# A two-layer hybrid decoder on one core: activations split ahead of a weight piece, and small work moved at the seam and in the tail

### Which function is being tuned?

```python
# x: (1, 256, 1024) float32
h = rmsnorm(x, norm_mix[0]);  x = x + diff_attention(h, ...)           # 8 heads
h = rmsnorm(x, norm_ffn[0]);  x = x + swiglu(h, ffn_w_gate, ffn_w_up, ffn_w_down)   # 2816 wide
h = rmsnorm(x, norm_mix[1]);  x = x + rglru_block(h, ...)              # 1280 wide
h = rmsnorm(x, norm_ffn[1]);  x = x + moe_swiglu(h, router, wg, wu, wd)
out = rmsnorm(x, norm_final)

def moe_swiglu(t, router, wg, wu, wd):       # 8 experts, each 1024 x 3584
    top_v, top_i = top_k(t @ router, 2)
    gates = softmax(top_v)
    comb = sum(one_hot(top_i) * gates)
    for e in range(8):
        out = out + comb[:, e] * ((silu(t @ wg[e]) * (t @ wu[e])) @ wd[e])
```

### What does the change do?

All arithmetic stays the same, except that three matmuls more run whose result nobody reads (`keep_warm`). What moves:

- In every expert pass, the split of the third block's activations goes ahead of weight piece 34 on ScalarE and on VectorE.
- In the first pass, the three blocks of bookkeeping for further passes (`further_pass`) go from behind pieces 25, 26 and 27 to behind pieces 19, 27 and 32.
- The scaling of the full rows (`hn` by `rstd`) goes from ahead of the first pass into it, behind pieces 6 and 7; a one-element SiLU stands in its place.
- At the seam between the recurrent block and the experts, additions to the residual go ahead of a low half of a weight piece, `h_low(0)` goes behind the routing, two matmuls for the slots' roots go from ahead of the first pass into it, and one high half goes ahead of two small copies.
- In the tail, the last pass's down products come in another order, as do ScalarE's squares.

```diff
@@ scalar engine
             y_high(2)
+            hi_upto(P_OUT + 4)
             y_high(3)
             y_high(4)
-            hi_upto(P_OUT + 4)
...
             hi_upto(P_MOE + HR - 1)
-            act.wait_ge(h_lo_ok, 3)
-            for b in range(NB):
+            nc.scalar.activation(warm[:, 2:3], nt[:, 0:1], ACT.Silu)
+
+            def full_row(b):
+                act.wait_ge(h_lo_ok, 3)
                 nc.scalar.activation(hn[:, b, :], hn[:, b, :], ACT.Copy, scale=rstd[:, b:b + 1]).then_inc(hn_ready, 1)
...
                 silu(0)
-                hi_run(6, 11)
+                for b in range(NB):
+                    hi_run(6 + b, 6 + b)
+                    if isinstance(p, int):
+                        full_row(b)
+                hi_run(8, 11)
...
                 silu(3)
+                eT_split_hi(2)
                 hi_run(34, 34)
-                eT_split_hi(2)
...
-            for half in range(2):
+            def y_high_rows(half):
...
+            y_high_rows(0)
+            out_squares(0, 0)
+            y_high_rows(1)
+            out_squares(0, 1)
+            out_squares(1, 0)
+            out_squares(1, 1)
@@ vector engine
-            lo_upto(P_MOE)
+            lo_upto(P_MOE - 1)
             dve.wait_ge(sum_ps, 5)
             add_to_x(2, 0, 0)
...
-            h_low(0)
+            lo_upto(P_MOE)
             dve.wait_ge(piece_used, P_MOE)
             add_to_x(5, 1, 1)
...
             variance(3)
+            h_low(0)
             h_low(1)
...
-            dve.wait_ge(sroot_ps, 1)
-            V.tensor_copy(slot_root, ps[:, D0 + 1, 0:1]).then_inc(sroot_ok, 1)
...
             lo_upto(P_MOE + HR - 1)
+            dve.wait_ge(sroot_ps, 1)
+            V.tensor_copy(slot_root, ps[:, D0 + 1, 0:1]).then_inc(sroot_ok, 1)
...
-                lo_run(18, 22)
+                lo_run(18, 19)
+                if first:
+                    further_pass(0)
+                lo_run(20, 22)
...
-                for j in range(25, 28):
-                    lo(j)
-                    if first and j - 25 < XP:
-                        further_pass(j - 25)
-                lo_run(28, 34)
+                lo_run(25, 27)
+                if first:
+                    further_pass(1)
+                lo_run(28, 32)
+                if first:
+                    further_pass(2)
+                lo_run(33, 33)
                 eT_split_lo(2)
-                lo_run(35, 36)
+                lo_run(34, 36)
@@ tensor engine
-            keep_warm(0, 4)
+            keep_warm(0, 6)
...
-            keep_warm(0, 2)
+            keep_warm(0, 3)
...
-            pe.wait_ge(rstd_ok, 4)
-            for b in range(NB):
-                ins = T.matmul(ps[:, D0 + 1, 0:1], onehot[:, b, :].bitcast(F32), rstd[:, b:b + 1],
-                               start=b == 0, stop=b == NB - 1)
-            ins.then_inc(sroot_ps, 1)
...
                 columns("gate", 0, GB, True)
+                if first:
+                    pe.wait_ge(rstd_ok, 4)
+                    for b in range(NB):
+                        ins = T.matmul(ps[:, D0 + 1, 0:1], onehot[:, b, :].bitcast(F32), rstd[:, b:b + 1],
+                                       start=b == 0, stop=b == NB - 1)
+                    ins.then_inc(sroot_ps, 1)
                 columns("up", 0, UB)
...
-                    for q, half in ((0, 0), (1, 0), (2, 0), (0, 1), (3, 0), (1, 1)):
+                    for q, half in ((0, 0), (1, 0), (0, 1), (2, 0), (1, 1), (3, 0), (2, 1)):
                         down_last(q, half)
                     scatter(0)
-                    down_last(2, 1)
                     down_last(3, 1)
```

More of the change, by code:

```diff
@@ L874, in _, with out_squares @@
                                      scale=slot_cur[:, 1:2]).then_inc(ys_hi, 1)
-                for b in range(NB):
[L876 to L879, removed]
+            def out_squares(half, b):
+                o = slice(512 * half, 512 * half + 512)
+                act.wait_ge(sc_ok, NB * half + b + 1)
+                nc.scalar.activation(squares[:, b, o], xres[:, b, o], ACT.Square, scale=D ** -0.5,
+                                     accum_out=ss4[:, b, half:half + 1]).then_inc(sq_ready, 1)
+            y_high_rows(0)
[4 more added lines that the diff above has]
+            out_squares(1, 1)
             root(4)
```

### What does the profiler show before the change?

How to read it: one execution, slowest core, us unless ns; L and a number is a source line. 1 busy time by engine, 2 the same in 40 slices (tenths; PEclk the granted TensorE clock), 3 DMA queues, 4 the chain that set the end, 5 groups by cost and what they waited for, 6 DMA issues and landing times.

```text
span 1388.1 us, 18275 instructions
## 1 busy us (share of the span) xinstructions
PE 1370.2 (99%) x6798; PEld 1154.0 (83%) x6798; DVE 1121.4 (81%) x954; ACT 933.6 (67%) x739; POOL 67.1 (5%) x79
## 2 busy tenths in 40 slices
PE   9999999999999999999999999999999999999997
PEld 8988888899977878888888888888888888888885
DVE  6776554469978989898888989889898898988886
ACT  5755443355848767777777777777777686777764
POOL 4000000001210000000000000000000000000000
PEclk9999999999999999999999999999999999999999
DMA  9544655643478999999999999999999999999992
GB/s 313 180 142 161 220 195 192 233 153 102 173 281 336 390 368 359 393 407 347 389 388 361 372 388 410 340 393 386 360 376 386 410 334 385 401 354 380 387 363 94
DMA packets 147266, 437.39 MB, mean 315 GB/s; under 512 B 7241, under 2 KB 30402, under 8 KB 147218
## 3 DMA queue, kind: packets, MB, share of 16 engines
q1 hardware_dynamic: 143264, 424.44, 81.4%
q0 software_dynamic: 3600, 11.76, 2.9%
q10 hardware_dynamic: 354, 0.54, 0.1%
HBM read 428.83 MB, written 7.88 MB: 315 GB/s over the span
## 4 chain that ended last, share of the span: by engine, by line
PE 92%; DVE 5%; ACT 1%; issue 1%; DMA 1%; DVEq 0%; SPq 0%; ACTq 0%
PE ps L1518 86%; DVE w_lo L1387 2%; PE ps L1972 2%; ACT w_hi L517 1%; DVE w_lo L908 1%; PE ps L1809 1%; PE ps L2034 0%; DMA work<-in_moe_w_gate_dram 0%; PE ps L1604 0%; PE ps L1734 0%; DMA xres<-in_x_dram 0%; DVE split L1397 0%; PE ps L1842 0%; PE ps L1574 0%; DVE work L1223 0%
## 5 line engine op out<-in xcount | busy, mean ns | idle before, releaser
L517 ACT ACTIVATE w_hi<-w_ring 128x2048 fp32r<-128x2048 f32 (+1 forms) x258 | 487.3, 1902 | 168.7 <-PE ps L1518 159.9
L1387 DVE TENSOR_TENSOR w_lo<-w_ring,w_hi 128x2048 fp32r<-128x2048 f32 x191 | 434.1, 2289 | 70.2 <-ACT w_hi L517 70.1
L1518 PE MATMUL ps<-w_hi,xt_hi 128*128 128x512 f32 (+1 forms) x1152 | 450.0, 391 | 2.5 <-ACT work L828 1.8
L1518 PE MATMUL ps<-w_lo,xt_hi 128*128 128x512 f32 (+1 forms) x1152 | 445.5, 387 | 0.0
L1518 PE MATMUL ps<-w_hi,xt_lo 128*128 128x512 f32 (+1 forms) x1152 | 445.1, 386 | 0.0
L1518 PE MATMUL ps<-w_hi,split 128*128 128x512 f32 x1152 | 357.2, 391 | 1.7 <-DVE w_lo L1387 0.5
L517 ACT ACTIVATE w_hi<-work 128x2048 fp32r<-128x2048 f32 x144 | 275.3, 1918 | 116.3 <-PE ps L1518 113.3
L1387 DVE TENSOR_TENSOR w_lo<-work,w_hi 128x2048 fp32r<-128x2048 f32 x141 | 320.9, 2289 | 35.2 <-ACT w_hi L517 34.7
L1518 PEld LDWEIGHTS ps<-w_hi,split 128*128 128x128 f32 x1152 | 214.4, 188 | 49.5 <-issue 4.4
L1518 PEld LDWEIGHTS ps<-w_hi,xt_hi 128*128 128x128 f32 x1152 | 216.5, 188 | 46.7 <-ACT work L828 2.2
L1518 PEld LDWEIGHTS ps<-w_lo,xt_hi 128*128 128x128 f32 x1152 | 216.4, 188 | 44.3
(11 more groups left out here) (281 smaller groups left out, 690.2 us busy)
## 6 DMA issues: line engine op xcount, KB each, us to landing
w_ring<-in_moe_w_up_dram SPq DMA_DIRECT2D x72, 1024.0 KB, 8.4
w_ring<-in_moe_w_down_dram SPq DMA_DIRECT2D x72, 1024.0 KB, 6.7
work<-in_moe_w_gate_dram SPq DMA_DIRECT2D x64, 1024.0 KB, 7.9
w_ring<-in_moe_w_gate_dram SPq DMA_DIRECT2D x48, 1024.0 KB, 7.2
work<-in_moe_w_up_dram SPq DMA_DIRECT2D x40, 1024.0 KB, 7.7
work<-in_moe_w_down_dram SPq DMA_DIRECT2D x40, 1024.0 KB, 6.6
w_ring<-in_attn_w_qkv_dram SPq DMA_DIRECT2D x11, 1024.0 KB, 11.3
w_ring<-in_ffn_w_gate_dram SPq DMA_DIRECT2D x11, 1024.0 KB, 5.1
```

Of the source, the lines that this page charges most:

```text
L517: return nc.scalar.activation(out, in_, ACT.Copy)
L1387: V.tensor_tensor(w_lo[:, half_slot(n), :], land(n), w_hi[:, half_slot(n), :].bitcast(F32), ALU.subtract).then_inc(lo_ready, 1)
L1518: ins = T.matmul(acc, stationary, moving, start=start and k == 0, stop=stop and k == 2)
```

### What were the times without the change?

| what | before |
|---|---|
| time, median of 3 runs | 1391.66 us (1389.97 to 1393.56) |
| profiled execution, its own time | 1389.9 us |
| profiled execution, span | 1388.1 us |
| TensorE (PE) busy | 1370.2 us (99%) |
| VectorE (DVE) busy | 1121.4 us (81%) |
| ScalarE (ACT) busy | 933.6 us (67%) |
| chain that ended last | PE 92%, DVE 5%, ACT 1%, issue 1%, DMA 1% |
| data moved | 437.39 MB, mean 315 GB/s |

### What was expected?

TensorE was taken to bound the kernel where the change acts, so only places where it stands still could be won back. The gains summed to 6.0 us, giving 1385.7 us, between 1382.9 and 1388.8 us.

### What happened to the run time?

The kernel needs nearly the same time, 0.45% less.

The changed kernel takes 1384.88 us (median of 6 runs, 1384.74 to 1385.93), the kernel before 1391.81 us in the same comparison (6 runs, 1389.86 to 1393.56). The ratio is 0.9955, with a 95% interval of 0.9945 to 0.9965: faster by 6.9 us at the medians.

A forecast was written before the change was run, and what follows sets the result against it.

The forecast's parts named there:

- The seam's SiLU: Seam into the experts: moving full-row scaling and table load shortens TensorE's 1.8 us wait for the first SiLU; 1.1 us gained.
- The first pass's bookkeeping: First expert pass: three bookkeeping blocks close together on VectorE, once spread out, should fit into its slack; 1.5 us gained.
- The tail: Kernel's end: a half of the output is inserted ahead of a weight piece that came 0.7 us late; 0.7 us gained.
- The split in every pass: Third block of each pass: splitting activations before piece 34 removes about 0.38 us; 2.5 us over seven passes, first's 0.4 extra.
- piece 34 isn't pushed back: Slower case: early split delays piece 34 on ScalarE, TensorE waits 0.4 us in each of eight passes; 1395.5 us, slower 0.03.
- The residual additions: Seam: the residual sum ahead of a weight piece removes a 0.6 us wait; 0.2 us net after the low part's cost.
- The price of the low part: Routing chain on VectorE: the first low part of the normalized rows now sits there and lengthens it; 0.4 us taken off.

### Why was the prediction right, and where two of its terms were not?

**The outcome.** Faster was forecast, 1385.7 us with a range of 1382.9 to 1388.8 us; 1384.88 us was measured. What made the kernel faster is that TensorE, which was busy for 99% of the span in both profiles, no longer stands still, or stands still for a shorter time, in five kinds of places. Four were measured by putting one part of the change back into the changed kernel: with the scaling of the full rows back ahead of the first pass and the table load back ahead of its SiLU it took 1386.10 us (+1.22), with the bookkeeping back in one cluster 1386.07 us (+1.19), with the residual additions back behind the weight piece (and the first low part of the normalized rows back where it was) 1385.93 us (+1.05), with the split of the third block's activations back behind piece 34 1385.87 us (+0.99). That is 4.45 us. The fifth, the tail, comes from the traces alone: the stretch from the last pass's first transposes to the end shrank by 1.0 us. Of that, 0.2 us belong to the split, for with the split put back this stretch is 0.2 us longer; 0.8 us are left. Together 5.3 us, against 5.1 us between the two profiled spans and the 0.15 us that the profiled execution of the changed kernel lost ahead of its first 144 matmuls. There is no single large cause.

**The seam's SiLU: right.** The prediction counted 1.1 us of a wait of 1.8 us, because the low half of the next piece comes hardly earlier, behind the gate weights. The trace after shows a wait of 0.64 us for that low half at this place, and the part is worth 1.22 us.

**The first pass's bookkeeping: right, a little high.** Predicted 1.5 us, measured 1.19 us. With the three blocks together, TensorE waits 0.75 us at piece 28, and the pass takes 120.63 us instead of 119.54 us.

**The tail: right in size, from the wrong row.** Predicted 0.7 us, 0.8 us by the traces. The wait for a low half ahead of the last products is gone. But the prediction took its length from the longest of two waits, 0.7 us, and that one lies at piece 28 of the first pass (0.75 us), where the bookkeeping was already counted. The tail's wait is listed with 0.55 us (TensorE's timeline of the kernel before):

```profile
1366.05 0.39 PE L1518 MATMUL ps<-w_lo,split 128*128 128x512 f32 x1
1366.99 0.73 PE L1518 MATMUL ps<-w_hi,split 128*128 128x512 f32 x2 [0.55 <-DVE w_lo L1387]
1367.56 0.40 PE L1518 MATMUL ps<-w_lo,split 128*128 128x512 f32 x1
1367.79 0.62 PE L1518 MATMUL ps<-w_hi,split 128*128 128x512 f32 x2
1368.25 0.39 PE L1518 MATMUL ps<-w_lo,split 128*128 128x512 f32 x1
```

Its cost is higher than it is listed. Between the starts at 1366.05 and 1366.99 us lie 0.94 us where 0.23 us is usual, and the two matmuls behind the wait take 0.57 us to the next start instead of 0.46 us: 0.82 us in all, which is the tail's gain. The listed wait counts from the end of a matmul's record, 0.39 us behind its start, while undisturbed matmuls start every 0.23 us. So the term came out near by luck: a wait that was too long for this place stood in for a cost that the list shows too short.

**The split in every pass: the step failed in size.** The prediction counted "about 0.38 us" for each of seven passes behind the first and put them down as 2.5 us (seven times 0.38 us would be 2.7 us); it named 0.4 us more in the first pass. The loss of 0.38 us does go, and piece 34 isn't pushed back until TensorE waits for it: the 72 matmuls there run through in 16.35 us. But VectorE computes the low half of piece 36 before the fourth block's gated product. Once the matmuls run through, the transposes that need this product come up as it ends: in a middle pass they now begin 0.03 us late and take 1.09 us instead of 0.87 us. That gives back 0.25 us of 0.38 us, and six middle passes gained 0.81 us together when the split alone was moved; the first pass gained 0.1 us by it (119.54 us, and 119.64 us with the split put back). In all the part is worth 0.99 us and not the 2.5 us of the sum. The step that was left out is to ask, behind a removed wait, for the next place where the faster engine meets the slower one. Moving the product ahead of piece 36 wasn't tried.

**The residual additions: the step failed in size, the other way.** The prediction took the 0.6 us of one wait, took 0.4 us off for the low part that now sits in the routing chain, and kept 0.2 us; the part is worth 1.05 us. What was mis-sized is the wait. With the old order in the changed kernel it is 1.18 us long, and the eight transposes behind it take 1.09 us instead of 0.87 us: 1.4 us. In the kernel before, a wait of 0.34 us six microseconds earlier had already let VectorE catch up, so that 0.60 us were left to see; the transposes began at nearly the same time (401.59 and 401.55 us). That earlier wait went with a high half that moved up on ScalarE, which had no term of its own in the sum; moved up without the additions, it only makes the second wait longer. The price of the low part was about right: from the routing's selection to the first low half of the gathered rows VectorE takes 4.85 us in the changed kernel (410.64 to 415.49 us) and 4.50 us with the old order (411.89 to 416.39 us), 0.35 us more.

**The sum.** The two misses, 1.5 us too much and 0.85 us too little, partly cancel; with 0.3 us too much for the bookkeeping and 0.1 us too little each for the SiLU and the tail, 6.0 us were forecast and 5.3 us gained. The forecast took its 6.0 us off 1391.66 us, a median that isn't on the lowest level of the kernel before; off the lowest level, 1389.9 us, the same sum would have given 1383.9 us. That the measured time came so near is luck in good part: the sum was too large by 0.75 us, the time it was taken from too high by 1.8 us, and these partly cancel as well.

**Why the medians differ by more than the traces.** The kernel before doesn't have one time. Of its 32 runs in three comparisons 17 lie between 1389.67 and 1390.39 us and 15 between 1391.46 and 1393.70 us; where the clock was listed, the upper ones had a mean granted clock of 0.997 down to 0.993, and the lower ones nearly all 0.998. Four of the six runs beside the changed kernel's were upper ones, which makes 6.9 us out of 5.0 us between the lowest levels (1389.9 and 1384.9 us). None of the 28 runs of the changed kernel and of the four kernels with one part put back stands more than 1.4 us above the lowest of its kernel. Why is open. With the scaling of the full rows and the table load moved alone, one run of ten was an upper one, which points to the wait of 1.8 us at the first SiLU. But with these two put back into the changed kernel the wait is there again, 1.64 us long, and none of six runs rose more than 1.4 us above the lowest, though two had a mean clock of 0.996. Another candidate is the three extra matmuls. They stand in all of the steady kernels and not in the one with the rows moved alone, and at their place the trace of the kernel before lists two waits of TensorE that the trace after doesn't:

```profile
PE ps L1874 <- DVE sel L1316: 0.5, 1, 0.5
...
PE ps L1887 <- DVE split L1323: 0.4, 1, 0.4
```

No kernel tried them alone, and no profile caught an upper execution.

### What carries over to other kernels?

Where one engine bounds a loop, price a removed wait together with the next wait of the same engine in the same loop: here 0.38 us a pass was taken away and 0.25 us came back a few microseconds later. A wait in a trace is only the part of a lateness that earlier waits haven't hidden, so a part of a change can be worth more than the wait it removes, as well as less. And read what a wait of TensorE costs from the distances between starts: in the tail 0.55 us were listed and 0.82 us lost; at the split in every pass the chain showed 0.10 us and 0.38 us were lost. When a kernel's runs stand on levels, look at the granted clock of each run before comparing medians, and take the size of each part from kernels that stay on one level.

### What did the runs show of the hardware?

VectorE's subtraction of 128 x 1024 numbers took quite different times at its two places. In the kernel before, from its timeline (VectorE, then GpSimd):

```profile
405.33 1.90 DVE L1288 TENSOR_TENSOR split<-hn,split 128x1024 fp32r<-128x1024 f32 x1 [0.53 <-ACT split L517]
```

```profile
404.88 1.27 POOL L472 TENSOR_TENSOR hn<-xres,gain 128x512 f32<-128x512 f32 x1 [0.81 <-DVE xres L1013]
```

In the changed kernel, the group of the same instruction (count, busy us, mean ns, idle before), and GpSimd's two products there:

```profile
L1303 DVE TENSOR_TENSOR split<-hn,split 128x1024 fp32r<-128x1024 f32 x1 | 1.2, 1217 | 0.0
```

```profile
403.59 3.27 POOL L472 TENSOR_TENSOR hn<-xres,gain 128x512 f32<-128x512 f32 x1 [2.53 <-DVE xres L1028]
407.15 1.28 POOL L472 TENSOR_TENSOR hn<-xres,gain 128x512 f32<-128x512 f32 x1 [0.29 <-DVE xres L1028]
```

At 405.33 us GpSimd's product was running until 406.15 us, and the subtraction took 1.90 us; with GpSimd idle it took 1.22 us. With the old order put back into the changed kernel it took 1.90 us again, beside a GpSimd product that ran from 404.84 to 406.11 us. The other way round, GpSimd's product that falls on the low half of a weight piece (VectorE from 403.43 us, 2.28 us long) took 3.27 us instead of 1.28 us: the lateness changed sides with the order. By the Trainium skill, page "SBUF — State Buffer", section "SBUF: two separate sides", VectorE and GpSimd share a pair of ports as an exclusive lock, and a VectorE instruction with two inputs in SBUF takes it against a GpSimd instruction that reads there. The trace agrees: 1.90 us against 1.22 us on VectorE, 3.27 us against 1.28 us on GpSimd. The delays, 0.68 and 1.99 us, are nearly the times for which the other engine's instruction still ran, 0.82 and 2.12 us.

The second thing not expected is how much the steadiness of the granted clock differs between kernels that do the same arithmetic in another order: 15 of 32 runs of the kernel before stand on the upper levels, with mean clocks down to 0.993, and none of 28 runs of the changed kernel and its four neighbours stands more than 1.4 us above the lowest of its kernel, with mean clocks of 0.996 to 0.999. Which part of the change steadies it was not shown.
